# The remainder of ten down-projection weight pieces made by an accumulating DMA, in place of VectorE's subtraction

### Which function is being tuned?

```python
def swiglu_ffn(xn, w_gate, w_up, w_down):
    return (jax.nn.silu(xn @ w_gate) * (xn @ w_up)) @ w_down

def reference(x, mem, ...):
    for l in range(DEPTH):                       # DEPTH = 1
        xn = rms_norm(x, norm_mix[l])
        mem_n = rms_norm(mem, norm_mem[l])
        # window attention, gated convolution and memory attention, each normalised, joined, times w_out
        x = x + hybrid_mixer(xn, mem_n, w_in[l], ..., w_out[l])
        x = x + swiglu_ffn(rms_norm(x, norm_ffn[l]), w_gate[l], w_up[l], w_down[l])
    return x
```

### Which lines change?

For the ten down pieces of the pairs 0 to 9, ScalarE writes the rounded piece to weights_high and then minus the raw piece, rounded as well, to weights_low. GpSimd then issues a DMA that reads the raw piece from HBM again and adds it to weights_low in place. VectorE's subtraction of these pieces is dropped. TensorE waits for the DMA's semaphore for these pieces, and the load into the raw slot waits for ScalarE's second write (and, as before, for the block sums).

```diff
@@ -286,6 +286,7 @@
         s.w_summed, s.wsh_ready, s.wsl_ready = sem("w_summed"), sem("w_sums_high_ready"), sem("w_sums_low_ready")
         s.h_summed, s.hsh_ready, s.hsl_ready = sem("h_summed"), sem("h_sums_high_ready"), sem("h_sums_low_ready")
         s.products_added = sem("products_added")
+        s.minus_high, s.low_added = sem("minus_high_ready"), sem("low_added")
         s.hh_ready, s.hl_ready, s.y_final, s.stored = sem("hh_ready"), sem("hl_ready"), sem("y_final"), sem("stored")
         s.dve_steps, s.act_steps, s.pool_steps = sem("dve_steps"), sem("act_steps"), sem("pool_steps")
 
@@ -323,9 +324,21 @@
             else:
                 engine.wait_ge(s.piece_used, counted.index(i) + 1)
 
+        added = [down_piece(p) for p in range(PAIRS - 1)]
+
         def wait_split(engine, i):
 
-            engine.wait_ge(s.low_ready, highs_after(i))
+            if i in added:
+                engine.wait_ge(s.low_added, 16 * (added.index(i) + 1))
+            else:
+                engine.wait_ge(s.low_ready, highs_after(i) - len([a for a in added if a < i]))
+
+        def wait_raw_read(engine, i):
+
+            if i in added:
+                engine.wait_ge(s.minus_high, added.index(i) + 1)
+            else:
+                wait_split(engine, i)
 
         def raw_count(i):
 
@@ -372,7 +385,7 @@
                 def load(i):
                     if i >= RAW_SLOTS:
 
-                        wait_split(sp, i - RAW_SLOTS)
+                        wait_raw_read(sp, i - RAW_SLOTS)
                         if i - RAW_SLOTS in [down_piece(p) for p in range(BY_SEVEN)]:
                             sp.wait_ge(s.w_summed, [down_piece(p) for p in range(BY_SEVEN)].index(i - RAW_SLOTS) + 1)
                     sp.dma_start(m.raw[:, i % RAW_SLOTS, :], d["pieces"][i]).then_inc(s.raw_in[i % RAW_SLOTS], 16)
@@ -884,6 +897,8 @@
                     if i >= SPLIT_SLOTS:
                         wait_used(act, i - SPLIT_SLOTS)
                     act.activation(weights(m.wh, i), m.raw[:, i % RAW_SLOTS, :], ACT.Copy).then_inc(s.high_ready, 1)
+                    if i in added:
+                        act.activation(weights(m.wl, i), m.raw[:, i % RAW_SLOTS, :], ACT.Copy, scale=-1.0).then_inc(s.minus_high, 1)
 
                 def high_chunk(i, c):
 
@@ -1566,8 +1581,6 @@
                 hidden(0)
                 low_hidden(0)
                 for p in range(1, PAIRS):
-                    if 3 * p + 14 < PIECES:
-                        low(3 * p + 14)
                     if 0 < p - 1 < BY_SEVEN:
                         sum_weights(dve, steps, p - 1)
                     if p - 1 < BY_SEVEN:
@@ -1618,6 +1631,12 @@
                         if n > 1:
                             steps.then_wait(done)
                     done.then_inc(s.mix_folded, 1)
+
+                def add_raw(p):
+
+                    pool.wait_ge(s.minus_high, p + 1)
+                    pool.dma_start(weights(m.wl, down_piece(p)), d["pieces"][down_piece(p)],
+                                   accum_op=ALU.add).then_inc(s.low_added, 16)
 
                 def reset_sinks(u):
                     U[f"p{attention_unit(0, u)}"].wait_full(pool)
@@ -1659,7 +1678,10 @@
                 refine("mem1")
                 refine("y")
                 sum_weights(pool, steps, 0)
+                add_raw(0)
                 sum_hidden(pool, steps, 0)
+                for p in range(1, PAIRS - 1):
+                    add_raw(p)
 
 
 # ---- launch: eight cores, each with its own tokens and the tile before them; the host only lays data out ----
```

### What did one profiled run look like?

How to read it: one execution, slowest core, us unless ns; L and a number is a source line. 1 busy time by engine, 2 the same in 40 slices (tenths; PEclk the granted TensorE clock), 3 DMA queues, 4 the chain that set the end, 5 groups by cost and what they waited for, 6 DMA issues and landing times.

```text
span 305.8 us, 5294 instructions; the slowest of 8 cores (304.5 to 305.8 us)
## 1 busy us (share of the span) xinstructions
PE 300.0 (98%) x2100; PEld 273.0 (89%) x2100; DVE 235.0 (77%) x342; ACT 183.1 (60%) x278; POOL 29.3 (10%) x75
## 2 busy tenths in 40 slices
PE   7999999999999999999999999999999999999995
PEld 7888887899777788999999999999999999999984
DVE  0788864989888488759979696969698796967943
ACT  1479978896997968467373655544553637355300
POOL 1001052014312220360000000000000000000000
PEclk9999999999999999999999999999999999999999
DMA  5999992364005152553565547354546364560003
GB/s 164 321 323 341 332 352 107 147 223 181 2 2 199 77 179 99 198 215 136 192 223 189 225 139 257 154 176 180 199 150 264 137 241 173 175 239 2 0 2 137
DMA packets 8664, 53.91 MB, mean 176 GB/s; under 512 B 1088, under 2 KB 1216, under 8 KB 2880
## 3 DMA queue, kind: packets, MB, share of 16 engines
q1 hardware_dynamic: 8640, 53.57, 49.4%
HBM read 52.52 MB, written 1.05 MB: 175 GB/s over the span
## 4 chain that ended last, share of the span: by engine, by line
PE 95%; DMA 2%; DVE 1%; ACT 0%; issue 0%; SPq 0%
PE bank L159 27%; PE bank L160 27%; PE bank L161 27%; PE bank L426 2%; PE bank L568 2%; PE bank L579 2%; DMA x_then_y<-in_x 2%; PE bank L460 2%; PE bank L456 1%; PE bank L458 1%; PE bank L593 1%; PE bank L421 1%; PE bank L606 1%; PE bank L620 0%; DVE y_low L1383 0%; ACT y_high L1038 0%
## 5 line engine op out<-in xcount | busy, mean ns | idle before, releaser
L886 ACT ACTIVATE weights_high<-weights_raw 128x2048 fp32r<-128x2048 f32 x44 | 84.2, 1918 | 59.8 <-PE bank L161 59.7
L1211 DVE TENSOR_TENSOR weights_low<-weights_raw,weights_high 128x2048 fp32r<-128x2048 f32 x44 | 101.1, 2298 | 9.8 <-ACT weights_high L886 9.8
L159 PE MATMUL bank<-y_high,weights_high 128*128 128x256 f32 x352 | 99.2, 282 | 0.5 <-DVE y_low L1383 0.5
L161 PE MATMUL bank<-y_high,weights_low 128*128 128x256 f32 x352 | 98.9, 281 | 0.0
L160 PE MATMUL bank<-y_low,weights_high 128*128 128x256 f32 x352 | 98.9, 281 | 0.0
L159 PEld LDWEIGHTS bank<-y_high,weights_high 128*128 128x128 f32 x352 | 66.3, 188 | 1.1 <-issue 0.7
L160 PEld LDWEIGHTS bank<-y_low,weights_high 128*128 128x128 f32 x352 | 66.3, 188 | 0.4
L161 PEld LDWEIGHTS bank<-y_high,weights_low 128*128 128x128 f32 x352 | 66.3, 188 | 0.0
L159 PE MATMUL bank<-weights_high,hid_high 128*128 128x512 f32 (+1 forms) x70 | 25.6, 366 | 0.0
L160 PE MATMUL bank<-weights_low,hid_high 128*128 128x512 f32 (+1 forms) x70 | 25.6, 366 | 0.0
L161 PE MATMUL bank<-weights_high,hid_low 128*128 128x512 f32 (+1 forms) x70 | 25.5, 365 | 0.0
(11 more groups left out here) (251 smaller groups left out, 565.6 us busy)
## 6 DMA issues: line engine op xcount, KB each, us to landing
weights_raw<-in_pieces SPq DMA_DIRECT2D x44, 1024.0 KB, 6.0
weights_raw<-in_pieces SPq DMA_DIRECT2D x4, 512.0 KB, 9.3
mask<-in_masks SPq DMA_DIRECT2D x1, 1536.0 KB, 15.2
x_then_y<-in_x SPq DMA_DIRECT2D x2, 512.0 KB, 7.4
mem_rows<-in_mem SPq DMA_DIRECT2D x2, 512.0 KB, 15.3
out<-x_then_y SPq DMA_DIRECT2D x4, 256.0 KB, 2.5
halo_rows<-in_x SPq DMA_DIRECT2D x1, 512.0 KB, 9.9
ident<-in_ident SPq DMA_DIRECT2D x1, 64.0 KB, 1.8
```

What stands on the lines that cost most here:

```text
L159: pe.matmul(out, sh, mh, start=start, stop=False)
L161: return pe.matmul(out, sl, mh, start=False, stop=stop)
L886: act.activation(weights(m.wh, i), m.raw[:, i % RAW_SLOTS, :], ACT.Copy).then_inc(s.high_ready, 1)
L1211: dve.tensor_tensor(weights(m.wl, i), m.raw[:, i % RAW_SLOTS, :], weights(m.wh, i), ALU.subtract).then_inc(s.low_ready, 1)
```

### How long did it take before?

| | before |
|---|---|
| time, median of 3 (lowest to highest) | 307.75 us (307.14 to 307.91) |
| the profiled execution: time, span of its slowest core | 307.78 us, 305.8 us |
| spans of the 8 cores | 304.5 to 305.8 us |
| TensorE busy in the span | 300.0 us (98%), 2100 matmuls |
| VectorE busy | 235.0 us (77%), 342 instructions |
| ScalarE busy | 183.1 us (60%), 278 |
| GpSimd busy | 29.3 us (10%), 75 |
| the 16 DMA engines, mean busy share of the pieces' queue | 49.4%, 53.57 MB |
| granted TensorE clock | 1.0 |

### What was predicted before the run?

The prediction took TensorE to bound the kernel, with 95% of the chain; dropped subtractions give nothing, and ten stalls of 1.7 us add 17 us to 307.8 us, so 325 us, range 307 to 362.

### Did it help?

Run time went up by 20.9%.

| | before | after |
|---|---|---|
| time, median (lowest to highest), 10 runs each | 307.74 us (306.98 to 308.10) | 371.82 us (371.17 to 383.74) |
| ratio | | 1.2092 (95%: 1.207 to 1.2114) |
| the profiled execution: time, span of its slowest core | 307.78, 305.8 us | 370.33, 368.4 us |
| TensorE busy, idle in that span | 300.0, 5.8 us | 316.6, 51.8 us |
| VectorE busy | 235.0 us | 212.2 us |

The change makes the kernel 64 us slower (the ratio leaves out the one disturbed run, of 383.74). The span grew by 62.6 us: 46.0 us of it is idle time of TensorE (51.8 - 5.8), 16.6 us is busy time (316.6 - 300.0) with the same 2100 matmuls.

The account below looks back on a forecast made before the run.

Parts of the forecast that it names:

- the stall of a piece: TensorE's wait at the down product: at most 2.5 us a piece, taken as 1.7 us.
- the ten pieces were taken as alike: The timing of the down piece in the one pair shown was applied to all ten such pieces.
- TensorE's clock: On TensorE behind the stalls: the forecast had no term for a lower clock.
- Dropping ten subtractions gives nothing: VectorE's ten subtractions, 2.3 us each, are not on the path through TensorE, so dropping them gives nothing back.
- A piece has 11.35 us from the freeing of its slot to the down product: Time for the remainder in weights_low: ScalarE's two writes take 3.85 us, leaving the DMA 7.5 us from issue to landing.
- ScalarE's second write delays nothing: ScalarE has 3.76 us idle behind its first write, so the second, 1.9 us, delays nothing.
- The addition doubles the 2.7 us of a plain transfer: The added DMA also reads its destination: 5.4 us of transfer a piece, so 8.7 us to landing.
- Sharing with the next load costs half of that load: The added DMA shares the engines with the next raw load; half of its 2.7 us makes landing about 10 us.
- some is hidden in the gaps of the loads: Gaps left by the loads hide some of the at most 2.5 us of stall a piece, leaving 1.7 us.
- The sum is ten times the stall: Over the ten down pieces, 1.7 us of TensorE stall each adds 17 us to the kernel.
- If the adding DMA costs no more than a plain load: Strongest opposing case: the added DMA lands in about 6 us, below 7.5; time stays 307.8 us (within 0.3%: chance 0.25).

### Why was the prediction wrong?

The direction was right; the amount was not: forecast 325 us (307 to 362), measured 371.82 us. The main cause, shown by the runs: the remainder now arrives by a DMA that lands 11.1 us after its issue, where a piece has 7.2 us to spare (the first only 2.1), so TensorE stalls at each of the ten down products, 44.8 us in all on the slowest core, and behind eight of these stalls it runs the down product in part at half its clock. That DMA is late for two reasons, each shown by a kernel without it. With a plain copy in its place (which doesn't form the remainder), it landed in 8.2 us and the kernel took 331.6 us. With the addition kept but the next raw load held back until it had landed, it landed in 9.0 us and the kernel took 341.1 us. With both changes at once it landed in 5.6 us and the kernel took 316.0 us. The two are not additive in the time: with the load beside it the addition costs 40 us, without it 25, as there the copy lands inside the 7.2 us at nearly every piece. Whether the loads slow the added DMA in the DMA engines or in the memory behind them was not separated.

The steps of the forecast that failed: the stall of a piece was put at 1.7 us and is 3.9 us in the steady part; the ten pieces were taken as alike, and the first two stall for 10.2 and 6.3 us; and TensorE's clock was put at nothing, where it costs some 16 us.

Point by point:

- *Dropping ten subtractions gives nothing, as TensorE is the bound.* Right as far as the trace shows it: VectorE lost 22.8 us of busy time (235.0 to 212.2), and in the kernel before TensorE waited for VectorE for 0.7 us in all, and at none of these pieces.
- *A piece has 11.35 us from the freeing of its slot to the down product, of which ScalarE's two writes take 3.85 and the DMA may take 7.5.* Right for nine pieces, but for the 0.28 us to GpSimd's issue: landings of 11.12 and 10.69 us gave waits of 3.9 and 3.5 us, 7.2 us below each.
- *All ten pieces are like the one shown.* Wrong. The first of them has only 2.1 us to spare from GpSimd's issue, since ScalarE comes to it late, after other work, and not when its slot comes free:

```profile
134.57 0.63 ACT L1070 ACTIVATE hid_high<-hidden 128x512 fp32r<-128x512 f32 x1 [0.83 <-DVE hidden L1432]
135.11 1.90 ACT L899 ACTIVATE weights_high<-weights_raw 128x2048 fp32r<-128x2048 f32 x1
136.92 1.90 ACT L901 ACTIVATE weights_low<-weights_raw 128x2048 fp32r<-128x2048 f32 x1
```

  GpSimd issues at 139.13, TensorE is there at 141.3, and its wait is 10.2 us. At the second it waits 6.3 us behind a landing of 13.5 us; at the next seven 3.4 to 4.8 us, 3.9 in the mean; at the last, with no raw load beside it and 8.0 us to landing, 0.8 us.
- *ScalarE's second write delays nothing.* Nearly: with that write alone added to the kernel before, it took 309.7 us, 1.9 us more, and TensorE's only new wait was 1.3 us around that same first piece.
- *The addition doubles the 2.7 us of a plain transfer, so 8.7 us to landing.* The doubling is right: at the last piece, which has no raw load beside it, a copy took 5.0 to 5.2 us by core and the adding DMA 7.8 to 8.1 us, 2.8 us more; its packets hold the engines 5.2 us a piece, the copy's 2.7. The 8.7 us are 0.7 too high: they start from 6.0 us for a plain load, and a plain copy with nothing beside it took 5.1. (The 2.7 us are for 1 MB; a piece has 1.05 MB, 2.8 us.)
- *Sharing with the next load costs half of that load, 1.35 us, 10 us in all.* Too small: the ninth piece, with one raw load in flight beside its DMA, landed 10.4 to 12.0 us after its issue by core, the tenth, with none, 7.8 to 8.1 us, so one load beside it goes with 3.1 us more in the mean and not 1.35; and at most other pieces two loads ran beside it. Holding back the next load took 2.0 us off the adding DMA and 1.8 us off the copy (means of the cores' medians), with other loads still beside them. The Trainium skill, "DMA: Bandwidth & Descriptors", section "Queues, rings and completion order", has each DMA engine alternate by packets between the queues it has work for; the trace agrees in that neither queue goes first: in 11 us around one such DMA (234 to 245 us) the added DMA's packets held the engines for 46.3% and those of the raw loads for 41.8%. The loads land later too, at 5.7 to 6.6 us in the median by core, against 4.8 to 6.0 us before.
- *Of the 2.5 us of stall some is hidden in the gaps of the loads; 1.7 us.* Wrong, and nothing in the rows supported the discount: a landing that sits on the chain is charged in full, as the waits of 3.5 and 3.9 us show. Of the 2.2 us by which the steady stall was too small (1.7 to 3.9), 0.8 are this discount, 1.1 the landing (10 to 11.1) and 0.3 the way to GpSimd's issue.
- *The sum is ten times the stall.* Wrong: it leaves out TensorE's clock. Behind eight of the ten stalls its granted clock is 0.50 for a while, and the same 2100 matmuls took 316.6 us in place of 300.0. Not all of that need count, as the gate and up products have waiting time behind them, but the down product is on the chain. From a landing to the handover of the slot it was 7.4 us in the mean of nine periods, and 5.7 us in the one with the clock at 1.00 throughout, against 5.2 us for the down product before the change (225.09 to 230.32); so the clock costs 1.7 us a piece, some 16 us in nine (an estimate from these numbers), about what the busy time shows; the other 0.5 us a piece is there at a clock of 1.00 too. When the stalls of eight pieces were filled with 3.3 us of other matmuls each, the kernel took 364.4 us, 7.5 us less, and behind the stalls that vanished the clock stayed at 1.00. The Trainium skill, "TensorE: Matmul & The Clock Gate", section "What's actually happening", gives 1.2 and 2.4 GHz as the idle and the busy state of a gate that follows recent activity; the trace agrees in these stretches (0.50 behind a stall, 1.00 later).
- *If the adding DMA costs no more than a plain load and lands in about 6 us, the time stays at 307.8 us.* It costs more, and even so cheap a DMA would not have left the time as it was: the plain copy with the next load held back landed in 5.6 to 6.5 us in the median by core, and the kernel still took 316.0 us, 3.1 to 4.4 us of it for the stall at the first piece.

In numbers: forecast 17 us; measured on the slowest core 46.0 us more idle time (44.8 of it at the ten pieces: 10.2, 6.3, 27.5 for the next seven and 0.8) and 16.6 us more busy time, 62.6 us.

### What carries over to other kernels?

Work taken from an engine that isn't the bound is worth nothing, and what replaces it is judged by its latency against the slack of the tightest piece, the first one of a pipeline included, not by its bandwidth. A DMA that adds costs here 2.8 us more for a piece of 1 MB than a copy, and its landing must be priced with every load in flight beside it, here about 3 us for one. When the forecast has TensorE stall for some microseconds again and again, price the clock too: here a third as much on top of the stalls (16.6 to 46.0 us).

### What did the runs show of the hardware that was not expected?

- A DMA issued by GpSimd that copies 1 MB lands about as soon as a load of SyncE's queue: 5.0 to 5.2 us by core with nothing beside it, and 5.6 to 6.5 us in the median with the next load deferred, against 4.8 to 6.0 us in the median for the loads of the kernel before.
- With no raw load of its own core in flight the adding DMA took 7.8 to 8.1 us in the changed kernel (the last piece), but 7.9 to 9.2 us with the next load deferred (the first and the last). Something outside the core's own loads moves it by up to 1 us; what, stays open.
- The adding DMA's issue took GpSimd 0.86 us, the copy's 0.53 us.
- In the profiled execution of the kernel with the addition kept and the next load deferred, four of eight cores were granted 0.81 from about the second piece to near the end (97.41 us of TensorE's work in 100 us on core 4), neither of the two levels 0.50 and 1.00 that the other stretches show, with matmuls of 256 columns 0.133 us apart in place of 0.117. In its other three executions four or all eight cores had the same mean clock of 0.90. What sets this off stays open; the kernel before, on all eight cores and busier, stayed at 1.00.
